# The per-layer input cast to bf16 by GpSimd's queue and transposed in bf16

**Profile.** How to read it: one execution, slowest core, us unless ns; L and a number is a source line. 1 busy time by engine, 2 the same in 40 slices (tenths; PEclk the granted TensorE clock), 3 DMA queues, 4 the chain that set the end, 5 groups by cost and what they waited for, 6 DMA issues and landing times.

```text
span 3231.3 us, 50686 instructions; the slowest of 8 cores (3227.1 to 3231.3 us)
## 1 busy us (share of the span) xinstructions
PE 3154.9 (98%) x17879; PEld 1733.1 (54%) x17879; DVE 1232.7 (38%) x2246; ACT 940.7 (29%) x1763; POOL 744.8 (23%) x905
## 2 busy tenths in 40 slices
PE   7999999999999999999999999999999999999998
PEld 3444444444444444444666656666656665666665
DVE  2214643116213744114421575522252137543216
ACT  4114223115113423114421342321151234233114
POOL 3222213222222122221222211222222212212220
PEclk9999999999999999999999999999999999999999
DMA  9986679776877669877877666786578766488761
GB/s 170 90 84 71 63 75 95 75 72 62 85 77 76 74 66 89 83 73 106 115 85 81 65 66 73 75 78 68 56 66 86 79 64 71 49 82 79 69 63 56
DMA packets 845888, 251.54 MB, mean 78 GB/s; under 512 B 803374, under 2 KB 839598, under 8 KB 845616
## 3 DMA queue, kind: packets, MB, share of 16 engines
q0 software_dynamic: 831888, 220.52, 71.0%
q1 hardware_dynamic: 13760, 27.79, 2.9%
HBM read 459.33 MB, written 10.10 MB: 145 GB/s over the span
## 4 chain that ended last, share of the span: by engine, by line
PE 87%; DVE 6%; ACT 3%; issue 3%; DMA 1%; DVEq 0%; POOL 0%; ACTq 0%; SPq 0%; POOLq 0%
PE bank L629 84%; PE bank L690 2%; DVE sb_hT L1049 1%; DVE sb_levs L1162 1%; DVE sb_tmpB L1116 0%; PE bank L666 0%; DVE sb_tmpB L1121 0%; DMA sb_R<-xp 0%; DMA sb_unit<-w_ffn_up 0%; DVE sb_tmpB L1188 0%; PE bank L813 0%; DVE sb_tmpB L1112 0%; DVE sb_tmpB L1225 0%; DVE sb_cinp L1108 0%; ACT sb_R L925 0%
## 5 line engine op out<-in xcount | busy, mean ns | idle before, releaser
L629 PE MATMUL bank<-sb_hT,sb_unit 128*128 128x384 bf16 (+2 forms) x11200 | 2077.9, 343 | 16.1 <-ACT sb_hT L854 3.0
L629 PEld LDWEIGHTS bank<-sb_hT,sb_unit 128*128 128x128 bf16 x11200 | 1093.4, 98 | 924.0 <-issue 42.8
L629 PE MATMUL bank<-sb_R,sb_unit 128*128 128x512 bf16 (+2 forms) x5120 | 988.9, 342 | 0.4 <-DVE sb_R L1126 0.4
L629 PEld LDWEIGHTS bank<-sb_R,sb_unit 128*128 128x128 bf16 x5120 | 499.9, 98 | 407.8 <-issue 1.5
L1061 DVE TENSOR_TENSOR sb_R<-sb_tmpA,bank 128x512 bf16<-128x512 f32 (+2 forms) x440 | 261.2, 594 | 965.6 <-PE bank L629 941.0
L1273 POOL DMA_DIRECT2D sb_unit<-w_ffn_up x352 | 308.4, 891 | 922.2 <-PE bank L629 905.5
L902 ACT ACTIVATE sb_tmpA<-bank 128x512 f32<-128x512 f32 (+2 forms) x440 | 229.9, 523 | 946.5 <-PE bank L629 940.0
L886 ACT ACTIVATE sb_hT<-sb_xT 128x384 bf16<-128x384 f32 (+2 forms) x240 | 132.6, 554 | 610.1 <-DVE sb_xT L1069 531.9
L1273 POOL DMA_DIRECT2D sb_unit<-w_ffn_down x192 | 164.6, 862 | 565.9 <-PE bank L629 565.9
L1069 DVE SCALAR_TENSOR_TENSOR sb_xT<-bank,sb_xT 128x320 f32<-128x320 f32 (+2 forms) x160 | 95.5, 597 | 499.6 <-PE bank L629 499.2
L1273 POOL DMA_DIRECT2D sb_unit<-w_in x192 | 165.9, 882 | 445.7 <-PE bank L629 442.5
(11 more groups left out here) (153 smaller groups left out, 1312.6 us busy)
## 6 DMA issues: line engine op xcount, KB each, us to landing
sb_unit<-w_ffn_up POOLq DMA_DIRECT2D x352, 256.0 KB, 8.1
sb_unit<-w_in POOLq DMA_DIRECT2D x192, 256.0 KB, 7.3
sb_unit<-w_ffn_down POOLq DMA_DIRECT2D x128, 256.0 KB, 5.1
sb_unit<-w_ffn_down POOLq DMA_DIRECT2D x64, 192.0 KB, 4.5
sb_R<-xp SPq DMA_DIRECT2D x16, 512.0 KB, 11.7
sb_unit<-w_o POOLq DMA_DIRECT2D x32, 256.0 KB, 10.9
sb_unit<-w_ple_gate POOLq DMA_DIRECT2D x32, 256.0 KB, 6.0
yp<-sb_stage SPq DMA_DIRECT2D x10, 512.0 KB, 5.3
```

The source lines that it names most:

```text
L629: last = e.matmul(out, lt, rh, start=(i == 0), stop=(i == len(pairs) - 1))
```

**Starting point.**

| what | value |
|---|---|
| time, median of 3 runs | 3506.05 us (3235.77 to 3706.62) |
| the profiled execution | 3233.11 us |
| span of its slowest core | 3231.3 us |
| TensorE (PE) busy | 3154.9 us, 98% |
| VectorE, ScalarE, GpSimd busy | 38%, 29%, 23% |
| granted TensorE clock, mean of the cores | 0.997 to 0.998 |
| GpSimd's DMA queue | 220.52 MB, 71.0% of the 16 engines' span |
| SyncE's DMA queue | 27.79 MB, 2.9% |
| share of the chain that ended last | PE 87%, DVE 6%, ACT 3%, DMA 1% |

**Reference program.**

```python
def trunk_layer(x, p, conv_buf, pool_buf, start, w):
    h = rmsnorm(x, w['g_ffn1'])
    x = x + 0.5 * swiglu(h, w['w_ffn1_up'], w['w_ffn1_down'])
    ...
    x = x + merged @ w['w_o']
    h = rmsnorm(x, w['g_ffn2'])
    x = x + 0.5 * swiglu(h, w['w_ffn2_up'], w['w_ffn2_down'])
    h = rmsnorm(x, w['g_ple'])
    x = x + jax.nn.sigmoid(h @ w['w_ple_gate']) * (p @ w['w_ple_proj'])
```

**Modification.** The staging buffers become bf16, and the fetch of a block moves from SyncE's program to GpSimd's, whose queue casts on the way, with the same waits. The transposes take the bf16 block and the bf16 identity and write bf16 into a bank seen as bf16; ScalarE's copy reads it so. Its place in the list of steps is the same.

```diff
@@ -525,7 +525,7 @@
         pT = sb("pT", [128, 2, TT], BF16)
         units = [sb(f"unit{i}", [128, UNIT], BF16) for i in range(NUNIT)]
         stage = [sb(f"stage{i}", [128, D]) for i in range(2)]
-        pstage = [sb(f"pstage{i}", [128, 256]) for i in range(2)]
+        pstage = [sb(f"pstage{i}", [128, 256], BF16) for i in range(2)]
         tmpA = [sb(f"tmpA{i}", [128, 512]) for i in range(NTA)]
         tmpB = [sb(f"tmpB{i}", [128, 512]) for i in range(2)]
         rstd = [sb(f"rstd{i}", [128, 512]) for i in range(2)]
@@ -710,9 +710,10 @@
                     t, l, i = k
                     _, m = block(i)
                     w.wait_ge(*done(f"pin{i % 2}", t, l, i))
-                    b = take("ptr", *k)
+                    take("ptr", *k)
+                    b = banks_bf[bank_at[("ptr",) + k][0]]
                     for kk in range(2):
-                        last = e.transpose(b[:, kk * 128:kk * 128 + m], pstage[i % 2][:m, kk * 128:(kk + 1) * 128], ident[:m, :m])
+                        last = e.transpose(b[:, kk * 128:kk * 128 + m], pstage[i % 2][:m, kk * 128:(kk + 1) * 128], ident_bf[:m, :m])
                     last.then_inc(*tick("ptr", *k))
                 elif kind == "state":
                     l = k[0]
@@ -903,7 +904,8 @@
                 elif kind == "pload":
                     t, l, i = k
                     t0, m = block(i)
-                    src = bank_of("ptr", *k)[:, 0:256].rearrange("p (k c) -> p k c", c=128)[:, :, :m]
+                    bank_of("ptr", *k)
+                    src = banks_bf[bank_at[("ptr",) + k][0]][:, 0:256].rearrange("p (k c) -> p k c", c=128)[:, :, :m]
                     e.activation(out=pT[:, :, t0:t0 + m], in_=src, func=AF.Copy).then_inc(*tick("pcopy", *k))
                 elif kind == "state":
                     l = k[0]
@@ -1271,6 +1273,15 @@
                         w.wait_ge(*done(*event))
                     src = slabs[key][q][0]
                     e.dma_start(out=slab_views(key)[q], in_=src.rearrange("(k p) c -> p k c", p=128)).then_inc(*land(f"unit{unit_of[key, q]}", key, q))
+                elif kind == "pload":
+                    t, l, i = k
+                    if i >= 2:
+                        w.wait_ge(*done("ptr", t, l, i - 2))
+                    elif l or t:
+                        pt, pl = (t, 0) if l else (t - 1, 1)
+                        w.wait_ge(*done("ptr", pt, pl, NBLK[pt] - 1))
+                    src = ps_[l, :, :] if i == 8 else pp[l, t * 1024 + i * 128:t * 1024 + (i + 1) * 128, :]
+                    e.dma_start(out=pstage[i % 2][:block(i)[1], :], in_=src).then_inc(*land(f"pin{i % 2}", t, l, i))
                 elif kind == "vn" and k[2] == 8:
                     l = k[1]
                     w.wait_ge(*done("lnin", l))
@@ -1307,15 +1318,6 @@
                         for q in range(2):
                             w.wait_ge(*part_in(("up", 0, 0, 0, 0), q))
                     e.dma_start(out=x_rows(i), in_=src).then_inc(*land(f"xin{i}", t, i))
-                elif kind == "pload":
-                    t, l, i = k
-                    if i >= 2:
-                        w.wait_ge(*done("ptr", t, l, i - 2))
-                    elif l or t:
-                        pt, pl = (t, 0) if l else (t - 1, 1)
-                        w.wait_ge(*done("ptr", pt, pl, NBLK[pt] - 1))
-                    src = ps_[l, :, :] if i == 8 else pp[l, t * 1024 + i * 128:t * 1024 + (i + 1) * 128, :]
-                    e.dma_start(out=pstage[i % 2][:block(i)[1], :], in_=src).then_inc(*land(f"pin{i % 2}", t, l, i))
                 elif kind == "state_in":
                     l, freed0, freed1 = k
                     w.wait_ge(*done(*freed0))
```

**Estimate beforehand.** The prediction took TensorE, working in order, to bound the kernel: 3233 us plus 24 and 24 us of stalls, less 6 us for bf16 transposes, gives 3275 us; it stated 3272 us, range 3240 to 3308 us.

**Outcome.** The edit cost 3.0% of the run time.

The changed kernel takes 3328.22 us (median of 5 runs, lowest 3327.59), and the ratio to the kernel before is 1.0295, with a 95% interval of 1.0275 to 1.0315: it is 3% slower. The median of the kernel before, 3390.79 us in these runs, holds runs in which one half of the chip was disturbed; its undisturbed runs took 3232.58 and 3235.77 us, and the ratio is made of undisturbed runs alone.

The account below looks back on a forecast made before the run.

Parts of the forecast that it names:

- TensorE bounds the kernel and has no slack there: Down projections: TensorE, busy 98% of the span, runs matmuls without a gap, so no stall can hide.
- Which blocks wait: Down projections, two layers: blocks 0, 2, 4, 6 stall in the first half, 0, 3, 6 in the second.
- How long a wait lasts: Before the blocks' transposes: about 3 us per stall in the first half, 4 in the second, 24 us each half.
- the landing of the fetch: Third block, first half: the cast fetch behind GpSimd's weight loads should land near 210 us.
- The clock: TensorE after pauses: half speed, 14 stretches of about 3 us extra, 3315 us; slower by over 2% had chance 0.18.
- The cheaper transposes: 34 transpose pairs on TensorE, 0.38 us each in float32, 13 us in all: bf16 saves half, 6 us.

**Why the prediction was wrong.**

**The main cause.** The change puts the fetches of the blocks behind the two or three weight loads that the end of a slab's products sets free. With the fetches issued ahead of those loads instead, after the same event and with the cast and the bf16 transposes kept, the time was 3234.21 us (ratio 0.9999) instead of 3328.22 (1.0295). TensorE works in order, waits 14 times for such a block, 72.0 us in all, and behind 13 of these waits works for some microseconds at half the clock (0.50 instead of 1.00), which costs another 25 us.

**That TensorE bounds the kernel and has no slack there: right.** The four sections in which the blocks are handled grew by 96.4 us, and the spans by 100.3: nothing of it was absorbed elsewhere.

**Which blocks wait: right.** The prediction named blocks 0, 2, 4 and 6 in the first half and 0, 3 and 6 in the second, for two layers, 14 waits. The profile has 14, and none at the other blocks.

**How long a wait lasts: wrong, the first term that was mis-sized.** The prediction took about 3 us in the first half and 4 us in the second, 24 + 24 = 48 us. The profiled core had 42.6 us in the first half and 29.4 in the second, 72.0 together, 5.1 on average and up to 7.2; the seven other cores had 60.6 to 68.5. The step that failed is the landing of the fetch. The prediction let it land where the last of the three weight loads was thought to land, and put that at 5.0 us after the load's issue.

Two things were wrong with this. First, the 5.0 us were misread: they belong to the first and smallest load of the group (192 KB). The two behind it (256 KB each) took 5.9 and 6.5 us before the change, so the last landed near 211.1 us and not 209.6. That is 1.5 us at the third block, and it stood in the trace of the kernel before. Second, with the fetches behind it the group itself came in later. At the third block the last load landed 8.8 us after its issue instead of 6.5, and the fetch right behind it, 8.2 us after its own issue, where the prediction's 210 us amounts to 4.5. It isn't the cast: with the fetch moved to the same place in float32, without a cast, the waits were 79.3 us.

The Trainium skill, "DMA: Bandwidth & Descriptors", section "Queues, rings and completion order", states that each DMA engine takes turns between the queues that it has work for. No run here shows the turns themselves: in the kernel before, where the fetch on SyncE's queue landed in 3.4 us, its 144 packets had all gone by 206 us, when only 48 of those of the three weight loads had. On GpSimd's queue this case measured 8.2 us behind the loads, against a median of 3.2 us ahead of them. A fetch issued just as late on SyncE's queue was not run, so how much of the 8.2 us comes from sharing the queue, and how much from the loads that keep the DMA engines busy, stays open.

**The clock: left out of the sum, the second step that failed.** The prediction had a fall of the clock as the way to a slower end, at 3315 us, with about 3 us extra for each wait, and put it at nothing in the sum. In the trace the granted clock goes from 1.00 to 0.50 during the waits of 6.34 and 6.08 us, and the products behind them took 6.20 and 7.55 us instead of 4.91. Over all 14 waits the slower products cost 25.0 us, 1.8 for each, so the fall came but was smaller than the 3 us. With 20 extra matmuls put in front of each of the 14 waits, so that TensorE worked instead of idling, the kernel took 3303.09 us instead of 3328.22, at a clock of 0.996 to 0.998: the same 25 us. The Trainium skill, "TensorE: Matmul & The Clock Gate", section "HAM oscillation — how this bites in real kernels", tells of the same pattern, a kernel whose bursts of matmuls are parted by waits for DMA and which begins each burst at the lower clock; the trace agrees, with 0.50 to 0.52 at the start of the product behind the waits of 6.34, 6.08 and 5.13 us, though not behind the shortest: behind the wait of 2.46 us the product ran at full speed.

**The cheaper transposes: right in sign, too large.** The prediction took 6 us. Two blocks without a wait between them are 5.08 us apart (202.29 to 207.37), against 5.18 before, so 0.1 us is saved for a block and 3.4 us over 34. With each fetch issued two blocks ahead, so that nearly no wait was left, the kernel took 3235.51 us, ratio 1.0011 with an interval of 0.9974 to 1.0048: at the end even that can't be seen.

**The sum.** Predicted: 3233 + 48 - 6 = 3275 us, stated as 3272 without a reason for the difference, with a range up to 3308. Measured terms: 72 us of waits, 25 of the clock, less 3.4, so 3233 + 94 = 3327 us, against 3328.2. It took both errors to leave the range: with the measured waits and no fall of the clock the sum is about 3302 us, with the predicted waits and the measured fall about 3303.

**What to carry to other kernels.**

A small transfer that moves to the queue of the bulk loads inherits their order: look at what the same event sets free ahead of it, and issue the small fetch first or a few steps earlier, either of which brought the whole 3% back here. A wait of several microseconds on a TensorE that else works without a break is priced at more than its length, since here 72 us of waiting cost about 25 us more in clock. When a group of transfers comes in one after the other, the landing to read is that of the last one, not of the first. And a cheaper format for 34 pairs of small transposes is worth about 3.4 us here, too little for these runs to resolve at the end.

**What the runs showed that was not expected.**

- With the fetches behind them, the weight loads of the group took 8.5 us to land (median of the two full loads at the third block) instead of 6.2. The windows of the change show the DMA engines at a share of 1.34 from 210 to 211 us, then 0.11 from 212 to 213, then 1.61 from 215 to 216, whereas before the share stayed between 1.26 and 1.83 from 208 to 211:

```profile
210.00:211.00 1.00, 1.00 (x7) 0.45 (x5) 0.00 (x0) 0.00 (x0) 1.00 (x2) 1.00 1.34 130
...
212.00:213.00 1.00, 0.61 (x3) 0.10 (x1) 0.50 (x1) 0.00 (x0) 0.00 (x0) 1.00 0.11 11
```

  With the float32 fetch at the same place there is such a lull too (a share of 0.30). At the next wait of the change, from 229 to 234 us, the share stays between 0.76 and 1.38, without a lull as deep. What makes the group come in later was not tried and stays open.
- Each cast fetch through GpSimd's queue took that engine 0.53 to 0.59 us of issuing, against 0.82 to 0.90 for a load of the down projection's weights; with the fetches issued two blocks ahead this and a queue share of 77.1% instead of 71.0% cost nothing that the end shows.
- A wait of 2.46 us was followed by a product at full speed (4.91 us), while one of 2.19 us, left behind 20 extra matmuls that filled the rest of the wait, was followed by one of 6.59 us at a clock of 0.50. The length of the wait alone does not tell whether the clock falls.
